# A two-block layer kernel: convolution taps divided between two engines, weights split ahead of them, and new orders of work around the norms

## The diff under test

POOL takes 27 of its tile's 31 taps, and DVE the last four, in a PSUM bank, and adds them. Block 16, the first query weights, is split ahead of POOL's first taps. The residual of tile m+1 is added before tile m is split and squared. The squares of the convolution's norm add up in PSUM, its table load comes after the squares, and 3 matmuls more stand ahead of its row sums. Several small matmuls of norms move by one step. In the state-space stage the dt chain starts before the last two norm tiles are done, POOL waits with weight block 4 until the low parts of all eight tiles are written, and the first convolution tile goes ahead of the dt chain on ACT and DVE. At its end the split of tiles 0 to 3 goes ahead of the last gated tile and its square, and the last group norm after tile 11.

```diff
@@ -86,7 +86,8 @@
 CONV_BY_DVE = [0, 1, 3]
-POOL_TAPS = {15: 3, 17: 4, 19: 24}
+POOL_K = 27
+POOL_TAPS = {16: 3, 17: 4, 19: 20}
@@ -453,6 +455,8 @@
             for n in range(DEPTH * LBLK, NBLK):
+                if n == DEPTH * LBLK + B_DT + 4:
+                    pool.wait_ge(x_split, DEPTH * 3 * KD + 2 * KD)
                 split(n)
@@ -541,10 +545,10 @@
                         row_factor(ps[4], l * 5 + 1)
-                    if t == T_KR + 1:
+                    if t == T_KR:
                         pe.wait_ge(kvn_ready, l * KKV + KKV)
                         row_stat(ps[4], l, 2, 1)
-                    if t == T_KR + 2:
+                    if t == T_KR + 1:
                         row_factor(ps[4], l * 5 + 2)
@@ -700,8 +704,8 @@
                     weighted(last, qt)
+                mixed(0, [0], [2])
                 row_stat(ps[7], l, 4)
-                mixed(0, [0], [2])
                 mixed(0, [1], [0, 1, 2])
@@ -725,7 +729,7 @@
                             row_stat(ps[4], l, 5)
-                        if j == 1 and kt == 3:
+                        if j == 1 and kt == 2:
                             row_factor(ps[4], l * 5 + 4)
@@ -883,7 +887,7 @@
                     row_stat(ps[4], DEPTH, 0)
-                if kt == 4:
+                if kt == 3:
                     row_factor(ps[4], DEPTH * 5)
@@ -1218,7 +1222,6 @@
                 sigmoid(3)
-                table(ACT.Exp)
                 for h in range(HEADS):
@@ -1245,6 +1248,7 @@
+                table(ACT.Exp)
                 values(0)
@@ -1265,9 +1269,9 @@
                         query_round(h + 2)
-                table(ACT.Sqrt)
                 for c in range(CT):
                     conv_square(c)
+                table(ACT.Sqrt)
                 sqrt(ps[7], 3, CONV_CH, epsc[:, :])
@@ -1394,10 +1398,10 @@
+            center(0, "B")
             act.wait_ge(small_dve, 1)
...
             AC.activation(aex[0:SH, :], prm[0:SH, C_AL, :], ACT.Exp).then_inc(small_act, 1)
-            center(0, "B")
             center(0, "C")
@@ -1457,16 +1461,18 @@
             z_silu(GROUPS - 1, 3)
-            gated_square(GROUPS - 1, 3)
...
-            for k in range(8):
+            for k in range(4):
+                y_round(k)
+            gated_square(GROUPS - 1, 3)
+            for k in range(4, 12):
                 y_round(k)
             norm_root(GROUPS - 1)
-            for k in range(8, DI // P):
+            for k in range(12, DI // P):
                 y_round(k)
@@ -1689,15 +1695,27 @@
                 PER = CONV_K + 1
+                STEPS = PER * len(CONV_BY_DVE) + CONV_K - POOL_K
...
                         i, k = divmod(nstep[0], PER)
+                        if nstep[0] == STEPS:
+                            return
+                        done = l * STEPS + nstep[0]
                         if i == len(CONV_BY_DVE):
-                            return
+                            dve.wait_ge(tap, done)
+                            a, u = ps[6][:, :], upad[:, POOL_CH, POOL_K + k:POOL_K + k + S]
+                            w = prm[:, pc + (L_CW + POOL_CH * CONV_K + POOL_K + k), :]
+                            if k == 0:
+                                ins = V.tensor_scalar(a, u, w, None, ALU.mult)
+                            else:
+                                ins = V.scalar_tensor_tensor(a, u, w, a, ALU.mult, ALU.add)
+                            ins.then_inc(tap, 1)
+                            nstep[0] += 1
+                            continue
                         c = CONV_BY_DVE[i]
-                        done = l * PER * len(CONV_BY_DVE) + nstep[0]
                         a, w = ps[6 + k % 2][:, :], prm[:, pc + (L_CW + c * CONV_K + k), :] if k < CONV_K else None
@@ -1864,6 +1882,8 @@
                         dve.wait_ge(pconv_done, l + 1)
+                        V.tensor_tensor(yconv[:, POOL_CH, :], ps[6][:, :], yconv[:, POOL_CH, :], ALU.add)
+                        dve.drain()
                         V.tensor_tensor(ssum[:, :], ssum[:, :], yconv[:, POOL_CH, :], ALU.add).then_inc(sum_ready, 1)
@@ -1882,7 +1902,14 @@
                 for c in range(CT):
-                    add_square(c, c == CT - 1, lq + (KKV + KQ + c), l * 6 + 4)
+                    dve.drain()
+                    dve.wait_ge(x_sq, lq + (KKV + KQ + c + 1))
+                    if c == 0:
+                        V.tensor_copy(ps[6][:, :], sq[:, 0, :]).then_inc(sq_used, 1)
+                    else:
+                        V.tensor_tensor(ps[6][:, :] if c < CT - 1 else ssum[:, :], ps[6][:, :], sq[:, c % 2, :],
+                                        ALU.add).then_inc(sq_used, 1)
+                dve.drain().then_inc(sum_ready, 1)
                 o_part(HEADS - 1)
@@ -1901,22 +1928,30 @@
-                def residual(m, b, index, n, gain, sqn, sums, total=ssum, raw=False):
+                def residual(m, b, index, n, gain, sqn, sums, total=ssum):
                     acc(index)
...
                         dve.drain().then_inc(acc_free[b], 1)
-                    if raw:
-                        dve.wait_ge(x_round, n + 1)
-                        V.scalar_tensor_tensor(raw_lo[m], xres[:, m, :], gain, raw_hi[m].bitcast(F32), ALU.mult,
-                                               ALU.subtract).then_inc(x_split, 1)
-                    else:
-                        split_x(m, n, gain)
+                    split_x(m, n, gain)
                     add_square(m, m == KD - 1, sqn, sums, total)
+                def mixed_in(m):
+                    b = W_O_BANK[m]
+                    acc(A_WO + m)
+                    V.tensor_tensor(xres[:, m, :], ps[b][:, :], xres[:, m, :], ALU.add).then_inc(x_new, 1)
+                    if b < 4:
+                        dve.drain().then_inc(acc_free[b], 1)
+                mixed_in(0)
                 for m in range(KD):
-                    residual(m, W_O_BANK[m], A_WO + m, l * 3 * KD + (KD + m), prm[:, pc + (L_GF + m), :], lq + (KKV + KQ + CT + m), l * 6 + 5, raw=True)
+                    if m + 1 < KD:
+                        mixed_in(m + 1)
+                    dve.wait_ge(x_round, l * 3 * KD + (KD + m + 1))
+                    V.scalar_tensor_tensor(raw_lo[m], xres[:, m, :], prm[:, pc + (L_GF + m), :], raw_hi[m].bitcast(F32),
+                                           ALU.mult, ALU.subtract).then_inc(x_split, 1)
+                    add_square(m, m == KD - 1, lq + (KKV + KQ + CT + m), l * 6 + 5)
@@ -2002,18 +2037,20 @@
             V.tensor_copy(rstd[:, :], ps[4][:, :])
-            for m in range(KD + 1):
-                if m < KD:
-                    V.scalar_tensor_tensor(xres[:, m, :], xres[:, m, :], prm[:, GN + 2 * KD + m, :], ps[4][:, :], ALU.mult,
-                                           ALU.mult).then_inc(xn_ready, 1)
-                if m:
-                    dve.wait_ge(x_round, (DEPTH * 3 + 1) * KD + m)
-                    V.tensor_tensor(x_lo[:, m - 1, :], xres[:, m - 1, :], x_hi[:, m - 1, :].bitcast(F32),
-                                    ALU.subtract).then_inc(x_split, 1)
-            dve.drain()
...
+            def normal_last(m):
+                V.scalar_tensor_tensor(xres[:, m, :], xres[:, m, :], prm[:, GN + 2 * KD + m, :], ps[4][:, :], ALU.mult,
+                                       ALU.mult).then_inc(xn_ready, 1)
+            def normal_low(m):
+                dve.wait_ge(x_round, (DEPTH * 3 + 1) * KD + m + 1)
+                V.tensor_tensor(x_lo[:, m, :], xres[:, m, :], x_hi[:, m, :].bitcast(F32), ALU.subtract).then_inc(x_split, 1)
+            def raw_factor_last(n):
+                dve.wait_ge(acc_ready, X_DT + n + 1)
+                V.tensor_tensor(ps[n][:, :], ps[n][:, :], rstd[:, :], ALU.mult).then_inc(raw_scaled, 1)
@@ -2021,6 +2058,22 @@
             V.tensor_copy(ident_r[:, :], ident[:, 0:SH])
+            normal_last(0)
+            for m in range(1, KD - 1):
+                normal_last(m)
+                normal_low(m - 1)
+            dve.wait_ge(acc_ready, X_DT + 1)
+            V.tensor_tensor(w[0], ps[0][0:SH, :], rstd[0:SH, :], ALU.mult).then_inc(acc_free[0], 1)
+            normal_last(KD - 1)
+            normal_low(KD - 2)
+            dve.drain()
+            V.tensor_scalar(w[0], w[0], prm[0:SH, C_DTB, :], None, ALU.add)
+            raw_factor_last(1)
+            dve.drain()
+            V.scalar_tensor_tensor(w[1], w[0], -1.0, w[0], ALU.mult, ALU.min).then_inc(small_dve, 1)
+            normal_low(KD - 1)
+            raw_factor_last(2)
+            dve.drain()
@@ -2041,19 +2094,10 @@
-            dve.wait_ge(acc_ready, X_DT + 1)
-            V.tensor_tensor(w[0], ps[0][0:SH, :], rstd[0:SH, :], ALU.mult).then_inc(acc_free[0], 1)
-            dve.drain()
-            V.tensor_scalar(w[0], w[0], prm[0:SH, C_DTB, :], None, ALU.add)
-            dve.drain()
-            V.scalar_tensor_tensor(w[1], w[0], -1.0, w[0], ALU.mult, ALU.min).then_inc(small_dve, 1)
-            for n in (1, 2):
```

(37 more changed lines are left out.)

## The computation

```python
def first_block(x, ...):
    for l in range(DEPTH):                      # DEPTH = 2
        p = _rmsnorm(x, g_mix[l]) @ w_in[l]
        q = _rmsnorm(p[..., :o1], g_q[l]) @ w_uq[l]            # 8 heads
        kv = _rmsnorm(p[..., o1:o2], g_kv[l]) @ w_ukv[l]
        y_attn = _mla_attention(...)
        u = a * jax.nn.sigmoid(gt)                             # a, gt: 512 channels of p each
        u = _dwconv(u, w_dw_conv[l], b_dw_conv[l])             # 31 taps
        u = jax.nn.silu(_layernorm(u, g_conv_ln[l], b_conv_ln[l]))
        x = x + jnp.concatenate([y_attn, u], axis=-1) @ w_o[l]
        z = _dwconv(_rmsnorm(x, g_ffn[l]) @ w_up[l], w_dw_ffn[l], b_dw_ffn[l])
        zg, zv = jnp.split(z, 2, axis=-1)
        x = x + (jax.nn.silu(zg) * zv) @ w_down[l]
    return _rmsnorm(x, g_final)

def ssd_mixer(u, ...):                          # first mixer of the second block
    z, xbc, dt = jnp.split(u @ w_in, ...)
    xbc = jax.nn.silu(causal_depthwise_conv(xbc, conv_w, conv_b))
    dt = jax.nn.softplus(dt + dt_bias)
    ...                                         # chunks of 128, 4 groups of 8 heads
    y = rms_norm((y * jax.nn.silu(z)) by group, norm_w)
    return y @ w_out
```

## Baseline

| | before |
|---|---|
| median of 3 runs | 2955.06 us (2954.56 to 2956.57) |
| the profiled execution's own time | 2955.9 us |
| its span | 2954.1 us |
| PE busy | 2804.8 us (95%) |
| DVE busy | 1751.6 us (59%) |
| POOL busy | 1754.5 us (59%) |
| ACT busy | 789.7 us (27%) |
| granted clock of TensorE, mean | 0.98 |

### Profiler output for the unedited kernel

How to read it: one execution, slowest core, us unless ns; L and a number is a source line. 1 busy time by engine, 2 the same in 40 slices (tenths; PEclk the granted TensorE clock), 3 DMA queues, 4 the chain that set the end, 5 groups by cost and what they waited for, 6 DMA issues and landing times.

```text
span 2954.1 us, 36470 instructions
## 1 busy us (share of the span) xinstructions
PE 2804.8 (95%) x13018; PEld 2296.5 (78%) x13018; DVE 1751.6 (59%) x1964; ACT 789.7 (27%) x1297; POOL 1754.5 (59%) x1000
## 2 busy tenths in 40 slices
PE   7899999999999999989998989999899998899998
PEld 6777888887777888867776778888777776788886
DVE  6885766338857665275655476074566666742644
ACT  3433222113333222025555121020222221310202
POOL 5795666666975666653442547676553333566663
PEclk9999999999999999989999999999999999899999
DMA  4102323332012223321111223222221111223221
GB/s 147 62 15 79 100 92 100 102 104 74 23 65 86 99 94 100 107 75 62 65 65 43 79 71 107 95 98 93 78 91 58 58 58 50 73 98 100 94 99 57
DMA packets 66481, 237.40 MB, mean 80 GB/s; under 512 B 7264, under 2 KB 7520, under 8 KB 66336
## 3 DMA queue, kind: packets, MB, share of 16 engines
q1 hardware_dynamic: 65504, 234.00, 23.9%
q10 hardware_dynamic: 832, 1.51, 0.2%
HBM read 233.38 MB, written 2.10 MB: 80 GB/s over the span
## 4 chain that ended last, share of the span: by engine, by line
PE 78%; DVE 10%; POOL 4%; DVEq 4%; issue 2%; ACT 2%; DMA 0%; ACTq 0%; SPq 0%; POOLq 0%
PE ps L472 23%; PE ps L478 23%; PE ps L475 23%; POOL ptmp L427 2%; PE ps L1079 2%; POOL yconv L432 1%; PE ps L862 1%; DVE qw L2371 1%; DVEq L2373 1%; PE ps L1115 1%; PE ps L865 1%; DVE xres L2265 0%; DVE ssum L1606 0%; PE ps L497 0%; DVE raw_a L1912 0%
## 5 line engine op out<-in xcount | busy, mean ns | idle before, releaser
L409 POOL TENSOR_SCALAR w_hi<-w_raw 128x1024 fp32r<-128x1024 f32 x437 | 476.8, 1091 | 1120.9 <-PE ps L472 1079.2
L411 POOL TENSOR_TENSOR w_lo<-w_raw,w_hi 128x1024 fp32r<-128x1024 f32 x437 | 1103.3, 2525 | 36.5
L472 PE MATMUL ps<-x_hi,w_hi 128*128 128x512 f32 x1960 | 788.1, 402 | 55.7 <-DVE x_lo L2257 16.3
L478 PE MATMUL ps<-x_hi,w_lo 128*128 128x512 f32 x1960 | 770.5, 393 | 0.0
L475 PE MATMUL ps<-x_lo,w_hi 128*128 128x512 f32 x1960 | 770.0, 393 | 0.0
L472 PEld LDWEIGHTS ps<-x_hi,w_hi 128*128 128x128 f32 x1960 | 372.8, 190 | 151.7 <-issue 25.3
L478 PEld LDWEIGHTS ps<-x_hi,w_lo 128*128 128x128 f32 x1960 | 372.0, 190 | 80.0
L475 PEld LDWEIGHTS ps<-x_lo,w_hi 128*128 128x128 f32 x1960 | 373.1, 190 | 78.3 <-issue 3.8
L472 PE MATMUL ps<-a_hi,w_hi 128*128 128x512 f32 x512 | 200.0, 391 | 0.0
L478 PE MATMUL ps<-a_hi,w_lo 128*128 128x512 f32 x512 | 199.2, 389 | 0.0
L475 PE MATMUL ps<-a_lo,w_hi 128*128 128x512 f32 x512 | 199.2, 389 | 0.0
(11 more groups left out here) (403 smaller groups left out, 4682.4 us busy)
## 6 DMA issues: line engine op xcount, KB each, us to landing
w_raw<-wts SPq DMA_DIRECT2D x437, 512.0 KB, 3.2
xres<-xT SPq DMA_DIRECT2D x2, 1024.0 KB, 8.9
outT<-xres SPq DMA_DIRECT2D x8, 256.0 KB, 2.0
pf<-pT ACTq DMA_DIRECT2D x2, 512.0 KB, 3.6
prm<-prm SPq DMA_DIRECT2D x1, 452.0 KB, 4.2
lev<-levels ACTq DMA_DIRECT2D x1, 384.0 KB, 2.9
wtmp<-pos SPq DMA_DIRECT2D x1, 128.0 KB, 2.8
ident<-identity SPq DMA_DIRECT2D x1, 64.0 KB, 10.7
```

What stands on the lines that cost most here:

```text
L409: nc.gpsimd.tensor_scalar(w_hi[:, s, :], w_raw[:, s, :], 1.0, 0.0, ALU.mult, ALU.add).then_inc(w_rounded[s], 1)
L411: nc.gpsimd.tensor_tensor(w_lo[:, s, :], w_raw[:, s, :], w_hi[:, s, :].bitcast(F32), ALU.subtract).then_inc(w_split[s], 1)
L472: mm = nc.tensor.matmul(out, whi, xhi, start=first, stop=False)
L478: return nc.tensor.matmul(out, wlo, xhi, start=False, stop=last)
```

## Timing with the edit

Change in run time: -0.48%.

The changed kernel took 2942.86 us (median of 5 runs, 2938.59 to 2943.69), against 2954.56 us before in the same comparison: a ratio of 0.9952, with a 95% interval of 0.9941 to 0.9963 (the quotient of the two medians alone is 0.9960). By the medians it is faster by 11.7 us; forecast were 30. The profiled execution has a span of 2941.1 us, and 2954.1 us before.

What follows compares the result with a forecast made beforehand. PE, busy 95% of the span, was taken as the bound; shortened waits gave 28 us, the clock 8 us more, less 5 us charged: net 31 us, so 2925 us was predicted, range 2911 to 2942 us.

Steps and rivals of the forecast that it cites:

- Feed-forward norm, 4 us a layer: Row sums of the feed-forward norm: a shorter round of residuals has the last sum ready for PE, 4 us off each layer.
- Convolution norm, 2.5 us a layer: Convolution's norm in each layer: the freed table load and the sums in PSUM give some 2.5 us a layer.
- Query weights, 7.6 us kept whole: PE's two waits on query weights, 7.6 us together, go entirely, as block 16 is split while POOL would otherwise wait.
- State-space start, half of 8.1 us: PE's 8.1 us wait on dt shrinks by half, DVE coming to dt some 4 us earlier; counted as 4 us.
- End of the state-space stage, 3.5 us: At the end of the state-space stage most of PE's 3.9 us wait on x_lo goes; counted as 3.5 us.
- Taps and query row sums, charged 5 us in all: Cost of DVE's four taps and addition, about 4 us a layer mostly in empty slots, and earlier query row sums: 5 us.
- the way to a slower kernel: Earlier query row sums find DVE behind, PE waits and drops to half clock, DVE's chain takes back state-space gains: 2965 us.
- Clock, 8 us back: Low clock after PE's waits: eight waits shrink, at about 1 us each, giving 8 us more.

## Review

### Why the prediction was wrong

The direction was right and the size was not: 30 us were forecast with a range of 2911 to 2942 us, and the kernel took 2942.9 us, 11.7 us below the 2954.6 us before. **The main cause: TensorE's waits were added up as if each microsecond taken off would stay, while behind most of them stands the same VectorE chain, so that TensorE arrives early and waits further on.** Putting the old state-space start back brought a 6.8 us wait back and left the time at 2942.8 us. On top, parts of the change made new stalls that were charged at a few microseconds: with all taps on GpSimd the kernel took 2932.5 us, and with the first query weights behind the first taps as before, 2937.8 us. One loss stood in no term at all: in the state-space stage a single VectorE addition took 2.62 us where it had taken 0.69, and TensorE lost 3.6 us of its lead there.

- **Feed-forward norm, 4 us a layer. Right in kind.** The row sums' wait fell from 4.1 to 1.2 us. With the residuals serial again the kernel took 2947.9 us, so the two layers' term was worth 5.0 us by the medians (7.7 by the ratios to the kernel before) where 8 had been put down; small waits behind it (1.4 and 1.2 us in layer 0) took part of it.
- **Convolution norm, 2.5 us a layer. Right, and larger in the trace.** The wait of 3.9 us on its row sums is gone, and from the last head to its factor TensorE gained 7.2 us in layer 0 (from 3.3 behind to 3.9 ahead), in part by making good what it had just lost and in part through the clock, 1.00 from 224 to 230 us instead of 0.56. No run undid this part alone.
- **Query weights, 7.6 us kept whole. This step failed, and by the medians its sign with it.** The wait went, but VectorE was still splitting keys and the rounded query came late; TensorE stood 2.3 us there in layer 0, with a clock of 0.66 behind it, and 2.2 us in layer 1. With the old order the kernel was 5.1 us faster by the medians and 2.4 by the ratios, of which the trace shows 1.3 and 1.0 us at this place. A wait has a second condition close behind it; the prediction did not ask when that one would be met.
- **State-space start, half of 8.1 us. Failed.** The wait fell to 0.6 us and TensorE was 9.5 us further ahead. Behind the scan of the step sizes 3.9 us of that were left (15.5 against 11.6 at the last norm), and 0.3 us after the slow addition in the first group. The old order put back, with the same slow addition in its trace: 2942.8 us, no difference. The head start went into a new wait of 1.8 us on a weight split that the change itself holds back and one of 2.0 us on VectorE, whose chain from the step sizes' first step to their scan grew from 27.1 to 30.5 us, 2.1 of them norm-tile steps that now stand inside it.
- **End of the state-space stage, 3.5 us. Mis-sized.** The single wait of 3.9 us on low parts became two of 1.05 and 3.41 us; two tiles were ready ahead of the last gated tile, and the third came behind it. TensorE's lead grew there by 2.0 us (from 11.9 to 13.9). No run undid this part alone.
- **Taps and query row sums, charged 5 us in all. The term furthest off.** The row sums of the query norm, one tile earlier, met a sum that was not there: 3.8 us of waiting in each layer, with 0.54 of the clock from 694 to 704 us in layer 1. It had been named as the way to a slower kernel, without a look at when VectorE finished that sum: its last addition ended at 84.2 us before (82.66 plus 1.50), and the row sums, at 85.0 us where they stood, would come a tile's 24 matmuls earlier. Put back, TensorE was ahead by 5.2 and 7.3 us at once, and the kernel took 2940.4 us, only 2.5 us less and within the noise, since key, value and query work on VectorE held it up next. The taps: taking all 31 back to GpSimd gave 10.4 us by the medians and 6.5 by the ratios; in the trace 4.0 and 3.9 us of TensorE's gain lie in the last heads of the two layers and 3.5 us at the addition in the state-space stage. With the four taps left out altogether and GpSimd still done early, the last heads gave 2.7 and 1.2 us. GpSimd's late last tap, for which VectorE had waited 4.8 us, had cost TensorE 0.2 us and was no reason to move work to VectorE.
- **Clock, 8 us back. Failed as a term of its own.** The low clock left the places where waits went (0.56 to 1.00, and 0.50 to 1.00) and turned up where new ones stood (0.54 and 0.66); over the whole span the mean went from 0.980 to 0.981.

An addition of two SBUF tiles on VectorE took 0.69 us when it began 0.07 us ahead of GpSimd's weight split, and 2.62 us when it began 0.29 us behind it; the split took 2.86 us in the first case and 2.37 in the second. The Trainium skill's page "SBUF — State Buffer", in "SBUF: two separate sides", says that VectorE instructions with two SBUF inputs and GpSimd instructions that read SBUF contend for one port pair that is held for a whole instruction, and that the one that starts first has it while the other blocks. The trace agrees. Early in the last head the same held for the sums of the convolution, 2.56 us against 0.69, with VectorE's taps there, and 2.76 us with them left out: TensorE's wait for the maxima (1.3 and 1.4 us) comes from GpSimd being done early and splitting weights at that moment. A rule that moves work from GpSimd to VectorE has to count this.

The three parts that were faster undone, the taps (10.4 us), the query weights (5.1) and the row sums (2.5), add up to 18.0 us by the medians and to 9.8 by the ratios to the kernel before (6.5, 2.4 and 0.9). The first is as much as the forecast fell short, but they were not undone together, the three share the same VectorE chain, and the intervals of single ratios are 3 to 5 us wide on either side; whether the sum would hold stays open.

### What to carry to other kernels

Before a wait of the bounding engine is booked as a gain, look up what it would wait for next: the second condition of the same instruction, and the engine that delivers several of them in a row. Where one helper engine feeds a whole stage, only what shortens that engine's chain counts, and a producer that waits on a slower helper costs nothing as long as the bounding engine is not behind it. When a check or a small matmul is moved one step earlier, compare the end of its last input with the new place, not with the old one.

### What the runs showed of the hardware that was not expected

- One flip in which of two instructions begins first, 0.07 us ahead or 0.29 us behind, decided 1.93 us on VectorE (2.62 less 0.69) and, with a 3.0 us wait in place of 0.7 and a clock of 0.72 from 1398 to 1404 us, 3.5 us of TensorE's lead. It went with VectorE's share of the taps in all eight traced kernels, slow in the five that have it and fast in the three that have not. The taps lie in attention, more than 500 us ahead of it, so part of a measured difference can lie where nothing was changed.
- What a stall costs beyond its length differs between like stalls. At the rounded query 2.3 us in one piece were followed by a clock of 0.66 in layer 0, at which 14 matmuls went through in five microseconds instead of 21; 2.2 us at the same place in layer 1 left the clock at 1.00, as did pieces of at most 1.3 us with the query weights late. Behind the 3.8 us on the moved row sums the clock was 0.84 from 84 to 94 us in layer 0 and 0.54 from 694 to 704 us in layer 1.
